# RWKV chunks with a head-masked residue and one product over both heads

### What is the reference?

```
def rwkv7_step(state, inp):
    r_t, w_t, k_t, v_t, kk_t, ka_t = inp
    sa = jnp.einsum('bhvk,bhk->bhv', state, -kk_t)
    state = (state * w_t[:, :, None, :] + sa[..., None] * ka_t[:, :, None, :]
             + v_t[..., None] * k_t[:, :, None, :])
    return state, jnp.einsum('bhvk,bhk->bhv', state, r_t)
```

### What does the change do?

The residue product now runs over both heads at once: AT is stored with zeros beside its blocks, in columns 0 to 63 or 64 to 127, twice as wide. TM also has a zero block beside each head, and half of each correction is one product over all 128 partitions. The transposed copy of the first XB is no longer made: VectorE writes AT and XB in halves by head, TM likewise. The three token transposes of a pair become three whole 128-partition transposes into another bank, and ScalarE copies them out in halves. The pair products go two pairs at a time, so that VectorE masks 512 columns in one operation. TensorE's order within a chunk is rearranged, with the state steps beside the corrections of levels 1 and 2.

```diff
-        AT = z("AT", 2, PAIRS, C)
+        AT = z("AT", 2, PAIRS, 2 * C)
-        TM = z("TM", PAIRS, C)
+        TM = z("TM", PAIRS, 2 * C)
 ...
+                def by_token(c, p):
+                    n = PAIRS * c + p
+                    if n:
+                        pe.wait_ge(S("ph_out"), n)
+                    t = slice(C * c, C * c + C)
+                    for k, x in enumerate((AA[:, p, t], RKV[:, PAIRS + p, t], RKV[:, 2 * PAIRS + p, t])):
+                        x = pe.transpose(BK[0:C, 1, P * k:P * k + P], x, IDENT[:, :])
+                    x.then_inc(S("bkv_t"), 1)
 ...
                     for q in range(G3):
-                        for h in HEADS:
-                            mm(BK[h, 2 + 2 * g, C * (G3 + q):C * (G3 + q) + C], XB[h, c % 2, g, 1, q, :], IDENT[h, h])
                         for h, o in CROSS:
-                            x = mm(BK[o, 3 + 2 * g, C * (G3 + q):C * (G3 + q) + C], IDENT[h, h], XB[h, c % 2, g, 1, q, :])
+                            x = mm(BK[h, 2 + 2 * g, C * (G3 + q):C * (G3 + q) + C], XB[o, c % 2, g, 1, q, :], IDENT[o, o])
 ...
-                    for h, o in CROSS:
-                        x = mm(BK[o, 2 + 2 * g, C * q:C * q + C], AT[h, c % 2, G3 * g + q, :], XB[h, c % 2, g, 0, q, :])
+                    for q in range(G3):
+                        x = mm(BK[:, 2 + 2 * g, C * q:C * q + C], AT[:, c % 2, G3 * g + q, :], XB[:, c % 2, g, 0, q, :])
 ...
                         if not last:
                             for h, o in CROSS:
-                                mm(BK[h, 2 + 2 * g, cols], XB[o, c % 2, g, 1, q, :], TM[o, p, :])
-                        for h, o in CROSS:
-                            x = mm(BK[o, 3 + 2 * g, cols], TM[o, p, :], XB[o, c % 2, g, 1, q, :])
+                                mm(BK[h, 2 + 2 * g, cols], XB[o, c % 2, g, 1, q, :], TM[o, p, o])
+                        if beside:
+                            beside(2 * (G3 * g + q))
+                        x = mm(BK[:, 3 + 2 * g, cols], TM[:, p, :], XB[:, c % 2, g, 1, q, :])
+                        if q == G3 - 1:
+                            x.then_inc(S(f"x_mm{g}"), 1)
+                        if beside:
+                            beside(2 * (G3 * g + q) + 1)
 ...
                     for n in range(levels):
+                        residue(c, n, 0)
+                        by_token(c, n + 1)
                         if n == 0:
+                            residue(c, n, 1)
 ...
                         elif n < 3:
                             if c:
-                                for k in range(5):
+                                for k in range(3):
                                     stepped_part(c - 1, n - 1, k)
+                            if n == 2 and not short:
+                                products(c + 1, 1)
+                            residue(c, n, 1)
+                        elif n == 3:
+                            products(c + 1, 2)
+                            residue(c, n, 1)
                         else:
 ...
+                                removed_pair(c, 0, q)
+                            residue(c, n, 1)
+                        state = (lambda k: stepped_part(c - 1, n - 1, 3 + k)) if c and n in (1, 2) else None
                         for g in range(2):
-                            corrected(c, n, g, n == levels - 1)
+                            corrected(c, n, g, n == levels - 1, state)
+                            if n == LEVELS - 1:
+                                transposed(c + 1, g)
 ...
# VectorE, the mask of the residue
-                    tt(TM[:, G3 * g:G3 * g + G3, :], cols(2 + 2 * g, 0), over(LVL[:, n, :]), ALU.mult)\
-                        .then_inc(S(f"t_mask{g}"), 1)
+                    for h in HEADS:
+                        tt(TM[h, G3 * g:G3 * g + G3, h], cols(2 + 2 * g, 0)[h], LVL[h, n, :].unsqueeze(1).to_broadcast([C, G3, C]),
+                           ALU.mult).then_inc(S(f"t_mask{g}"), 1)
```

More of the change, by code:

```diff
@@ L201, in decoder_trunk @@
         CPW = z("CPW", S5_L + 1, 2, 2 * P)
-        AT = z("AT", 2, PAIRS, C)
         XB = z("XB", 2, 2, 2, G3, C)
         NG = z("NG", PAIRS, C)
+        assert z.pos[0] <= wend - 4 * 3 * P
+        z = row(wend - 4 * 3 * P)
         LVL = z("LVL", LEVELS, C)
@@ L592, in _ @@
                     po.wait_ge(S("cleared"), n + 5)
+                po.wait_ge(S("w_used"), 22)
+                step(po.memset(AT[:, :, :, :], 0.0))
                 po.wait_ge(S("tilde"), 1)
+                step(po.memset(TM[:, :, :], 0.0))
                 po.memset(SS0[:, :, :], 0.0).then_inc(S("chunk_init"), 1)
@@ L862, in _, with pair_products @@
                 x.then_inc(S("wb_t"), 1)
-                def product_part(c, p, k):
+                def pair_products(c, j, i):
+                    n = 3 * c + j
+                    if i == 0 and n:
+                        pe.wait_ge(S("ph_dve"), n)
                     t = slice(C * c, C * c + C)
-                    n = PAIRS * c + p
[L868 to L871, removed]
-                    for h in HEADS:
[L873 to L878, removed]
@@ L880, in products @@
-                def products(c, p, lo=0, hi=5):
-                    for k in range(lo, hi):
-                        product_part(c, p, k)
+                    p, k = 2 * j + i // 2, i % 2
+                    for h in HEADS:
+                        x = mm(BK[h, 0, 2 * C * i:2 * C * i + 2 * C], (AA[h, p, t], RKV[h, PAIRS + p, t])[k],
+                               ALL[h, p:p + 21:20, t])
+                    if i == 3:
+                        x.then_inc(S("ph"), 1)
+                def products(c, j):
+                    for i in range(4):
+                        pair_products(c, j, i)
@@ L884, in transposed @@
+                def by_token(c, p):
+                    n = PAIRS * c + p
+                    if n:
[4 more added lines that the diff above has]
+                    x.then_inc(S("bkv_t"), 1)
                 def transposed(c, g):
-                    pe.wait_ge(S(f"x0{g}"), c + 1)
+                    pe.wait_ge(S(f"x0{g}"), 2 * (c + 1))
@@ L887, in transposed @@
                     if c:
-                        pe.wait_ge(S(f"x_up{g}"), (LEVELS + 1) * c)
+                        pe.wait_ge(S(f"x_up{g}"), (LEVELS + 1) * c - 1)
                     for q in range(G3):
-                        for h in HEADS:
-                            mm(BK[h, 2 + 2 * g, C * (G3 + q):C * (G3 + q) + C], XB[h, c % 2, g, 1, q, :], IDENT[h, h])
                         for h, o in CROSS:
-                            x = mm(BK[o, 3 + 2 * g, C * (G3 + q):C * (G3 + q) + C], IDENT[h, h], XB[h, c % 2, g, 1, q, :])
+                            x = mm(BK[h, 2 + 2 * g, C * (G3 + q):C * (G3 + q) + C], XB[o, c % 2, g, 1, q, :], IDENT[o, o])
@@ L894, in transposed, with residue @@
                     x.then_inc(S(f"x_mm{g}"), 1)
-                def residue_pair(c, n, g, q):
-                    if q == 0:
-                        pe.wait_ge(S(f"x_up{g}"), (LEVELS + 1) * c + n + 1)
-                    for h, o in CROSS:
-                        x = mm(BK[o, 2 + 2 * g, C * q:C * q + C], AT[h, c % 2, G3 * g + q, :], XB[h, c % 2, g, 0, q, :])
[L902 to L907, removed]
+                def residue(c, n, g):
+                    pe.wait_ge(S(f"x_up{g}"), (LEVELS + 1) * c + n + 1)
+                    for q in range(G3):
+                        x = mm(BK[:, 2 + 2 * g, C * q:C * q + C], AT[:, c % 2, G3 * g + q, :], XB[:, c % 2, g, 0, q, :])
+                    x.then_inc(S(f"t_mm{g}"), 1)
@@ L908, in corrected @@
+                def corrected(c, n, g, last, beside=None):
+                    pe.wait_ge(S(f"t_mask{g}"), 2 * (LEVELS * c + n + 1))
                     for q in range(G3):
@@ L912, in corrected @@
                             for h, o in CROSS:
-                                mm(BK[h, 2 + 2 * g, cols], XB[o, c % 2, g, 1, q, :], TM[o, p, :])
-                        for h, o in CROSS:
-                            x = mm(BK[o, 3 + 2 * g, cols], TM[o, p, :], XB[o, c % 2, g, 1, q, :])
-                    x.then_inc(S(f"x_mm{g}"), 1)
+                                mm(BK[h, 2 + 2 * g, cols], XB[o, c % 2, g, 1, q, :], TM[o, p, o])
[6 more added lines that the diff above has]
+                            beside(2 * (G3 * g + q) + 1)
                 def removed_pair(c, g, q):
@@ L926, in removed_pair @@
                         pe.wait_ge(S("ph_out"), PAIRS * c + G3 * (g + 1))
-                        pe.wait_ge(S("ph_dve"), PAIRS * c + G3 * (g + 1))
+                        pe.wait_ge(S("ph_dve"), 3 * c + 2 + g)
                     p = G3 * g + q
@@ L980, in kernel_taps @@
                     pe.wait_ge(S("s5_cp"), 1)
-                    pe.wait_ge(S("ph_out"), PAIRS * CHUNKS)
+                    pe.wait_ge(S("ph_dve"), 3 * CHUNKS)
                     for t in range(S5_TILES):
@@ L985, in kernel_taps @@
                             for i in range(2):
```

(119 more changed lines are left out.)

### What does the profiler show before the change?

One profiled execution on the slowest core, in us unless ns is written; L12 is line 12 of the kernel. 1 busy time (PEld: TensorE's weight loads), 2 busy tenths in 40 slices (PEclk: granted clock), 3 DMA queues, 4 the chain that ended last, 5 costly groups with the idle time before them and its releaser, 6 DMA issues.

```text
span 1550.2 us, 39380 instructions
## 1 busy us (share of the span) xinstructions
PE 1475.7 (95%) x16474; PEld 1385.0 (89%) x16474; DVE 867.2 (56%) x1487; ACT 693.6 (45%) x1120; POOL 118.6 (8%) x257
## 2 busy tenths in 40 slices
PE   8999977778999999999999999999899999999998
PEld 7899877677799999999999999955699999999886
DVE  5678844453656676665333544366456667665222
ACT  5556243345445444443223687377535434443111
POOL 1450194030000000000000000000000000000000
PEclk9999999999999999999999999999999999999999
DMA  5223000001123323323332222320023332333331
GB/s 158 68 60 92 22 5 4 5 4 34 41 86 91 95 84 91 94 82 107 91 97 66 78 81 82 93 103 1 15 82 95 95 95 84 92 95 107 93 93 73
DMA packets 210749, 113.67 MB, mean 73 GB/s; under 512 B 8032, under 2 KB 207410, under 8 KB 210642
## 3 DMA queue, kind: packets, MB, share of 16 engines
q1 hardware_dynamic: 210034, 109.93, 24.5%
q10 hardware_dynamic: 608, 2.16, 0.4%
HBM read 109.95 MB, written 2.13 MB: 72 GB/s over the span
## 4 chain that ended last, share of the span: by engine, by line
PE 89%; ACT 4%; issue 3%; DVE 3%; SPq 1%; DMA 0%; DVEq 0%; ACTq 0%
PE BK L668 86%; PE BK L1246 2%; ACT XB L1304 1%; ACT PTT L1304 1%; SPq L398 0%; ACT L1304 0%; DVE WLO L1817 0%; DVE SS L1817 0%; ACT ALL L1304 0%; ACT WHI L1304 0%; PE BK L1180 0%; ACT PR L1304 0%; DMA PRAW<-in_ffn_conv_b_dram 0%; DVE MQA L1817 0%; DVE TM L1817 0%
## 5 line engine op out<-in xcount | busy, mean ns | idle before, releaser
L1817 DVE TENSOR_TENSOR WLO<-RAW,WHI 128x1024 fp32r<-128x1024 f32 (+1 forms) x182 | 236.2, 1298 | 135.8 <-ACT WHI L1304 134.8
L1304 ACT ACTIVATE WHI<-RAW 128x1024 fp32r<-128x1024 f32 (+1 forms) x182 | 202.6, 1113 | 224.4 <-PE BK L668 223.5
L668 PE MATMUL BK<-YNH,WHI 128*128 128x264 f32 (+1 forms) x1216 | 248.2, 285 | 0.0
L668 PE MATMUL BK<-YNL,WHI 128*128 128x264 f32 (+1 forms) x1216 | 247.4, 285 | 0.0
L668 PE MATMUL BK<-YNH,WLO 128*128 128x264 f32 (+1 forms) x1216 | 247.4, 285 | 0.0
L668 PE MATMUL BK<-XNH,WHI 128*128 128x258 f32 (+1 forms) x1056 | 216.3, 286 | 0.6 <-DVE XNL L1824 0.6
L668 PE MATMUL BK<-XNH,WLO 128*128 128x258 f32 (+1 forms) x1056 | 213.5, 284 | 0.0
L668 PE MATMUL BK<-XNL,WHI 128*128 128x258 f32 (+1 forms) x1056 | 213.0, 283 | 0.0
L668 PEld LDWEIGHTS BK<-YNH,WHI 128*128 128x128 f32 x1216 | 189.2, 188 | 0.3 <-issue 0.2
L668 PEld LDWEIGHTS BK<-YNL,WHI 128*128 128x128 f32 x1216 | 188.6, 188 | 0.0
L668 PEld LDWEIGHTS BK<-YNH,WLO 128*128 128x128 f32 x1216 | 188.2, 189 | 0.0
(11 more groups left out here) (299 smaller groups left out, 2252.8 us busy)
## 6 DMA issues: line engine op xcount, KB each, us to landing
RAW<-in_ffn_w_up_dram SPq DMA_DIRECT2D x88, 512.0 KB, 3.9
RAW<-in_ffn_w_down_dram SPq DMA_DIRECT2D x32, 704.0 KB, 4.7
RAW<-in_odd_w_in_dram SPq DMA_DIRECT2D x24, 512.0 KB, 3.9
RAW<-in_even_w_in_dram SPq DMA_DIRECT2D x22, 512.0 KB, 3.9
CB<-cum_dram SPq DMA_DIRECT2D x8, 528.0 KB, 8.3
RAW<-in_even_w_out_dram SPq DMA_DIRECT2D x8, 512.0 KB, 4.2
RAW<-in_odd_w_out_dram SPq DMA_DIRECT2D x8, 512.0 KB, 4.1
XIN<-in_x_dram ACTq DMA_DIRECT2D x4, 512.0 KB, 5.7
```

The costliest lines, as they stand in the source:

```text
L668: return pe.matmul(o, l, r, start=start, stop=stop, skip_group_check=check)
L1304: return nc.scalar.activation(o, i, f, **kw)
L1817: return nc.vector.tensor_tensor(o, x, y, op)
```

### How fast was the old version?

| | |
|---|---|
| median of 3 runs (lowest to highest) | 1548.06 us (1547.34 to 1549.85) |
| profiled execution: its time, its span | 1551.88 us, 1550.2 us |
| TensorE (PE) busy, matmul records | 1475.7 us (95%), 16474 |
| VectorE (DVE) busy | 867.2 us (56%) |
| ScalarE (ACT) busy | 693.6 us (45%) |
| granted TensorE clock, mean | 0.998 |
| stretch 264 to 282 us, in the chunk loop: PE, DVE, ACT busy | 13.06, 7.61, 7.11 us of 18 |
| stretch 276.96 to 278.39 us: PE, DVE, ACT, GpSimd busy, DMA share | 0.00 of 1.43 us each, 0.00 |
| DMA queue of the instructions, 264 to 300 us | 10 packets, 0.16 MB |

### Did it help?

The kernel now needs 14.6% more time.

The changed kernel takes 1,793.88 us (median of 4 runs, 1,769.85 to 1,808.61) against 1,548.95 us (median of 4 runs). The forecast was 1,537 us, range 1,516 to 1,560. The spread of the changed kernel goes with the clock: its runs took 1,769.85, 1,780.52, 1,807.23 and 1,808.61 us at a mean granted TensorE clock of 0.948, 0.940, 0.923 and 0.922. Comparisons of whole times go by the two fast runs, whose mean is 1,775.2 us: 1.146 times as long as before, 95% interval 1.1395 to 1.1524, or 226 us more. The profiled execution is the longest of the four, 1,808.61 us, its span 1,806.9 us.

What follows compares the result with a forecast made beforehand. TensorE's array time was to become the bound: 19.1 us plus 0.3 us of waits, so a chunk falls from 20.7 to 19.4 us; 1.3 us in each of eight chunks, about 1 us more at the start: 1,537 us, range 1,516 to 1,560.

Steps and rivals of the forecast that it cites:

- TensorE is paced by instructions, and fewer of them free it: RWKV chunk loop: about 1,044 instructions a chunk instead of 1,440; by supply alone a chunk falls from 20.7 to about 15 us.
- A whole-array product costs 0.115 us for each use, and a crossed pair of quarters as much: Residue and corrections in the chunk loop: 0.115 us counted per whole-array use and per crossed pair, since whole products share with nothing.
- the sum: TensorE's array time a chunk: 3.1, 3.4, 4.3, 3.3 and 3.1 us for five levels, 1.9 us tail: 19.1 us.
- The strongest way to the other side: Chunk loop: 128-column weight loads not hidden, 0.16 us a whole product, 60 add 2.7 us a chunk; near 1,559 us.
- The split mask on VectorE is mostly hidden, 0.3 us a chunk: VectorE's mask in the chunk loop: two operations where one took 0.358 us, mostly hidden behind other products; 0.3 us of waits added.

### Why was the prediction wrong?

The change cost 226 us (1,775.2 us, the mean of its two fastest runs, instead of 1,548.95). The main cause: in each correction it sets a whole-array product between 64x64 quarter products, three times in a group, and TensorE loses time at each turn from one to the other. With every product kept but the three whole ones of a group set behind its quarters, the kernel took 1,654.6 us (one run), 121 us less. The loss at those turns is double, in the array's work and in the clock.

At full clock, a group of three corrections took 1.83 us when alternating and 1.25 us when grouped. The grouped order has four turns fewer, so a turn costs about 0.145 us. 68 such groups ((8 x 4 + 2) x 2) make 39 us. The Trainium skill, page "TensorEngine Tiling (Array Packing)", section "Key Properties", says that changing the tiling mode, not just the tile, drains TensorE; the trace fits that, by the 0.145 us, but doesn't show a drain as such.

The clock took the larger part. In the profiled execution (1,808.6 us, the longest) TensorE was busy 412.85 of 420 us between 200 and 620 us, yet its granted clock had a mean of 0.68, which is 2.4 GHz for 36% of that time and 1.2 GHz for 64%, about 270 us. One pair's correction took 0.63 us at the high level and 1.02 at the low one, so those 270 us would have been about 167: some 100 us, an estimate. The clock fell during this alternation: at 225.9 and 256.6 us with TensorE busy for the whole of the 3 us before, at 283.9 us soon after a wait of 0.89 us for a mask. In the grouped order it was as busy, and the clock was 1.00 from 240 to 480 us. The two estimates, 39 and 100 us, cover most of the 154 us between this execution and the grouped kernel; no run had the turns without the clock's fall.

Point by point:

- TensorE is paced by instructions, and fewer of them free it. The first half holds as far as the traces go: the waits without a visible reason, 26.0 us in 160 us of the loop before, are gone in the change, which has 14,740 matmul records instead of 16,474. They are also what shrinks (to 7.4 us) when only VectorE gets slower. No run isolated their cause. The Trainium skill, page "Runtime: NRT & Kernel Launch", section "Instruction fetch mechanics", gives blocks of 16 KiB, 256 instructions, and has the refill mostly hidden; the trace agrees on the block (0.16 MB in 10 packets) but shows stops of 1.44 and 1.46 us, 3.98 us apart. The second half fails: the time set free was far less than the work put in its place.
- A whole-array product costs 0.115 us for each use, and a crossed pair of quarters as much. This is the step that failed. The term was read from quarter products running four at once, each with its weights loaded beside the others' work. Three whole ones in a row took 0.237 us each. That alone, 516 products at 0.12 us more, is 62 us; from quarters everywhere to grouped whole products the kernel rose by 58 us (1,596.5 to 1,654.6). Between quarters, the turns came on top: a crossed pair with its whole product took 0.63 us at full clock, where the sum had 0.23.
- The strongest way to the other side: 0.16 us a product, because its weights aren't hidden, and 1,559 us. Right in kind, as the loads of three whole products took 0.75 us, no less than the products; but no row had shown the 0.16, it was too small, and there was no cost for a turn.
- The clock had no term at all. Before, it was 1.00 through the loop, and the sum took that over for a different mix of work.
- The split mask on VectorE is mostly hidden, 0.3 us a chunk. Much too little: splitting the mask, AT and the first XB in the kernel before cost 21 us, about 2.6 us a chunk; joining the mask and AT again, in the change with all its products on quarters, gave 27 us back. A 64-partition operation took 0.356 us, as long as the 128-partition one (0.358), and VectorE runs the mask behind the product block, AT, XB and the state. With the split alone, TensorE's idle time didn't grow (36.7 us of 160, against 38.1 before), as the new waits took the place of the unexplained ones; but they were up to 3.3 us long, the clock's mean was 0.94 instead of 1.00, and its busy work took longer. That the waits brought the clock down is likely, not shown.

So the 226 us are: 121 us for the alternation with its clock, 58 us for whole products as such, 27 us for the split mask and AT, 18 us left with all of that taken back, and 2 us by which the kernel before differed between the comparisons. These parts come from one order of taking things back; another could divide them otherwise. The 18 us are open: the new order, the whole token transposes, the split copies on ScalarE and the one split XB remain in that kernel, and none was tried alone. There TensorE was idle for 19.2 us of 160, half as long as before, at a mean clock of 0.97, so what is left shows in its own work more than in its waits.

### What carries over to other kernels?

Joining two quarter products into one block-diagonal product saves instructions, not array time: here four quarters that run at once were cheaper than one whole product. If both kinds are needed, put all of one kind together; each turn cost time here, and a TensorE that turned often lost its clock while it looked fully busy. Splitting an elementwise operation by partitions doubled its time, and what waits for it should be read at the one place where it stands in its engine's order, not from the engine's busy share. And when a kernel slows down with no more idle time than before, look at the clock of that stretch.

### What was not expected of the hardware?

- The granted clock was 0.68 on average over 420 us in which TensorE was recorded busy for 98%, and 0.98 over 200 us, as busy, with the same products in another order.
- A turn between 64x64 and whole-array float32 products cost about 0.145 us at full clock, an estimate from 1.83 and 1.25 us for a group.
- A whole-array float32 product of 64 columns took 0.237 us in a row of such products, where four 64x64 quarter products, running at once, took two steps of 0.05 to 0.06 us.
- With the mask, AT and the first XB each in two operations on VectorE, TensorE was idle no longer than before, but its clock fell to 0.94 and the kernel took 21 us more.
